# Token rows summed on TensorE instead of VectorE in a one-core PEER layer kernel

## The chip, the cores and the metric

One core of a Trainium2 chip runs the whole kernel. The metric is the device time of one launch in microseconds, the median of several runs.

## The reference, cut to what matters

128 context tokens and 512 latent tokens pass through one layer: projection, short convolution, attention, gated merge, output projection, LayerNorm, and then the PEER mixer, in which each token picks 128 of 16,384 experts:

```
u2 = x * (1 + sc2) + sh2                                   # x: after the first LayerNorm
experts, gates = top-16 of 16x16 sums, for 8 heads         # 128 experts per token
a = gelu(einsum('tkd,td->tk', expert_u[experts], u2))      # one dot product per expert
y = einsum('tk,tkd->td', gates * a, expert_v[experts])     # weighted sum of 128 value rows
out = layer_norm(ALPHA * x + ga2 * y)
```

All is float32; a row of either expert table has 1024 elements (4 KB).

## The kernel before, in words

The 640 tokens are five tiles of 128: tile 0 is the context, tiles 1 to 4 the latents. They are ranked in the order 0, 1, 3, 4, 2 (`ORDER`).

**Two ways to the experts.** Tiles 3 and 4 are "dense": TensorE multiplies them with every row of both tables. The tables come as 256 loads of 512 KB through a ring of four buffers, issued by SyncE: 64 loads for scores (`expert_scores`), 64 for values (`expert_values`), then again 64 and 64. Between the first scores and the first values lies the gate stage: 32 batches, in each of which VectorE builds one-hot matrices (`hot`, L1528, L1533), TensorE multiplies them (`place`, L764) and VectorE multiplies the product into the scores (`gate_products`, L1541).
Tiles 0, 1 and 2 are "gathered": GpSimd issues indirect DMAs, each of which brings one row for each of the tile's 128 tokens (512 KB) into one of eight buffers. `fetch` (L502 to L510) copies four numbers (L505) and issues four gathers (L510). Rows of `expert_u` go to `UR`, and VectorE takes dot products (L1257, two operands in SBUF); rows of `expert_v` are added by VectorE to a sum in PSUM (L1492, one operand in SBUF), one instruction of 1024 columns per row and token tile, 128 a tile.

**Stages.** After attention comes `section(1)`: eight merge units (L794, L797, L804, L806), then for each latent tile the output projection (L829), VectorE's LayerNorm (L1403 to L1412) and the transposes (L818), then the 16 query projections (L860) with the key scores (L848). VectorE does 128 value rows of tile 0 in between: 14 after each merge unit, 2 after each LayerNorm, 2 in each ranking step (`MERGE_ROWS`, `NORM_ROWS`, `RANK_ROWS`). Then follow the first 64 score loads. Beside them VectorE ranks and routes tiles 3, 4 and 2, with 13 of the 16 groups of eight dot products of tile 1 in between (`DOTS_AFTER`), and finishes tile 0 (`begin_finish(0)`, `end_finish(0)`). The gate stage begins when the 64 loads are scored and VectorE is there. After it come the last three groups of tile 1, `route(2)`, two groups of tile 2, and from load 100 of the ring on 112 "row pairs": one value row of tile 1 and one dot product of tile 2. Last are 16 value rows of tile 1, `finish(1)`, and the 128 value rows of tile 2, alternately in `UR` and `VR`, with `finish(3)` and `finish(4)` ahead of the last 24 of them, and `finish(2)`.

**Order.** Each engine runs its own list in order and waits on semaphores; nothing is reordered. SyncE, before it issues ring load 132, waits until the first 128 loads are used up, and issues seven loads (three rows of parameters and x1 of four tiles) ahead of the ring.

Of the kernel before, what the change touches and what calls it, by code (L numbers as in the profile page):

```python
# [25 lines left out]
P = 128  # L26
# [28 lines left out]
LAG = 2  # L55

# [81 lines left out]
def backbone(nc, x_prompt, x_sample, xT, ck_T, cache_v, c_T, w_ada, b_ada, w_in, convw_T, w_branch,  # L138
# [10 lines left out]
    with ExitStack() as ctx:  # L149
# [57 lines left out]
        VR = [UR] + [[at(26624 + 1024 * i, D) for i in range(GROUP)]] * (TILES - 1)  # L207
        U2B = [at(47104, D), at(44032, D), at(25600, D)]
        X1B = [at(1024, D)] + [at(37888 + 1024 * (e - 1), D) for e in range(1, TILES)]
        PRM2 = [[at(2048 + 1024 * i, D) for i in range(3)], [at(34816 + 1024 * i, D) for i in range(3)]]  # L210
# [33 lines left out]
        RIGHT_HIGH = [buf[:, :, 0:CTX] for buf in (Aq, Bk)]  # L244

# [62 lines left out]
        product, lifted = sem("product"), sem("lifted")  # L308

# [46 lines left out]
        def all_stored(eng):  # L356

            eng.wait_ge(store_out[0], 80)
            eng.wait_ge(store_out[1], 48)

# [17 lines left out]
        def _(sp):  # L378
# [49 lines left out]
            def load_norm(s):  # L428
                for dst, src in zip(PRM2[s], (mods_d[s:s + 1, 5 * D:6 * D], ln2_g[0:1, :], ln2_b[0:1, :])):
                    sp.dma_start(dst, src.partition_broadcast(P)).then_inc(prm2_in, 16)  # L430
# [9 lines left out]
            for n in range(STREAM):  # L440
                if n == RING:
                    sp.wait_ge(q_done, 4 * TILES)
                    all_stored(sp)
                    load_x1(0)
                    load_norm(0)
                if n == KEYHALF:
                    store_y(0)
                    sp.wait_ge(placed, BATCHES)
                if n == 2 * KEYHALF + RING:
                    sp.wait_ge(ring_out, 2 * KEYHALF)  # L450
                    load_norm(1)
                    for e in ORDER[1:]:
                        load_x1(e)
                if n >= RING:
# [15 lines left out]
        def _(pool):  # L470
# [31 lines left out]
            def fetch(side, table, b0, source, slots):  # L502
# [5 lines left out]
                for b in range(b0, b0 + 4):  # L508
                    land = (u_land, v_land)[side][b]
                    pool.indirect_dma_start(slots[b], None, table[0], bass.IndirectOffsetOnAxis(  # L510
                        ap=NUM[side][:, b:b + 1], axis=0)).then_inc(land, 16)

            def last_values():

                e = GATHERED - 1
                pool.wait_ge(u_free, HK * GATHERED + GROUP)
                with pool.Fori(0, GROUPS // 2) as g:
                    for k in range(4):
                        first, b0 = 2 * GROUP * g + 4 * k, 4 * (k % 2)
                        pool.wait_ge(v_free, 2 * GROUP * g + (HK * e + 4 * k - 4))  # L520
                        fetch(k // 2, expert_v, b0, EID[e % 2][:, bass.ds(first, 4)], UR if k < 2 else VR[e])

            def stretch(n, u=None, v=None):

                with pool.Fori(0, n) as g:
                    for b0 in (0, 4):
                        if v:
                            e, g0 = v
                            pool.wait_ge(v_free, GROUP * g + (HK * e + GROUP * g0 + b0 + 4))
                            fetch(1, expert_v, b0, EID[e % 2][:, bass.ds(GROUP * g + (GROUP * g0 + b0), 4)], VR[e])  # L530
                        if u:
                            e, g0 = u
                            pool.wait_ge(u_free, GROUP * g + (HK * e + GROUP * g0 + b0 + 4))
                            fetch(0, expert_u, b0, EID[e % 2][:, bass.ds(GROUP * g + (GROUP * g0 + b0), 4)], UR)
# [27 lines left out]
            routed(2)  # L562
            pool.dma_start(U2B[2], u2_d[2 * P:3 * P, :]).then_inc(late_u2_in, 16)
# [4 lines left out]
            last_values()  # L568
# [3 lines left out]
        def _(pe):  # L572
# [151 lines left out]
            def expert_scores(m):  # L724
# [4 lines left out]
                elif m >= 4:  # L729
                    pe.wait_ge(dgelu_out, m - 3)  # L730
                elif m >= 2:
# [51 lines left out]

            def section(s):
# [36 lines left out]

                for e in tiles:
# [9 lines left out]
                    if e > tiles[0]:  # L832
                        turn_u2(e - 1)
# [18 lines left out]
                for i in range(4 * tiles[0], 4 * tiles[-1] + 4):  # L852
# [12 lines left out]
                    if i > 4 * tiles[0]:  # L865
                        key_scores(i - 1)
                key_scores(4 * tiles[-1] + 3)
# [11 lines left out]
            for i in range(BATCHES):  # L879
                place(i)  # L880
            for n in range(KEYHALF):
# [811 lines left out]
```

## Time and profile before

| | us |
|---|---|
| median of 3 runs | 2172.23 (2171.87 to 2173.9) |
| profiled execution, its own time | 2182.75 |
| its span | 2180.9 |
| PE busy | 1791.1 (82%) |
| VectorE busy | 1502.8 (69%) |
| GpSimd busy | 935.3 (43%) |
| DMA, mean over the span | 307 GB/s |

The page cuts the span into 40 slices. The DMA queues moved 276 to 390 GB/s in most of the first half, 161, 1 and 218 GB/s in the three slices about the gate stage, and 403 to 410 GB/s from about 1470 us to 2070 us. The page's chain of work that ended last gives 32% of the span to PE, 22% to DMA and 19% to VectorE. All offsets are microseconds from the span's start. An fp32 matmul is recorded as two instructions.

### The profile page before, as it was taken

To read this page: it belongs to the slowest core of one execution; us is meant where nothing else is said; L and a number is where in the kernel's file an instruction comes from. 1 tells how busy PE (TensorE), PEld (TensorE's weight loads), DVE (VectorE), ACT (ScalarE), POOL (GpSimd) and SP (SyncE) were. 2 spreads that over 40 slices of the span, in tenths; PEclk is the share of its full clock that TensorE was granted. 3 is DMA by queue.
4 is the path that set the end of the run, shared out by engine and by line. 5 is a ranking of instruction groups with operands and counts; after the bars stand their busy time and mean duration, and the time that the engine had idled before them with its cause. 6 is when DMAs were issued, how large, how long until landed. Compare 5 with 4: busy or idle time off the path is not lost.

```text
span 2180.9 us, 22124 instructions
## 1 busy us (share of the span) xinstructions
PE 1791.1 (82%) x7634; PEld 1188.3 (54%) x7634; DVE 1502.8 (69%) x2739; ACT 285.9 (13%) x754; POOL 935.3 (43%) x996
## 2 busy tenths in 40 slices
PE   3878799989999849999999758999799999998000
PEld 1557644356544325998888654444488884443000
DVE  1121376789678768989997997736566675568998
ACT  0020010046300000111011472000000000000000
POOL 1020017567545542035555203146556655546662
PEclk8889899989998979999999999999899999999555
DMA  8776548888899997049989405689999999999994
GB/s 366 316 281 267 212 143 290 279 319 296 290 366 328 338 336 276 24 164 340 363 327 391 161 1 218 244 322 410 409 409 409 409 409 409 409 403 410 409 369 166
DMA packets 166675, 670.15 MB, mean 307 GB/s; under 512 B 19340, under 2 KB 19468, under 8 KB 160940
## 3 DMA queue, kind: packets, MB, share of 16 engines
q0 software_dynamic: 112480, 410.79, 50.6%
q1 hardware_dynamic: 50352, 245.91, 29.0%
q10 hardware_dynamic: 3744, 12.14, 1.6%
q8 instruction: 61, 1.00, 0.2%
q14 instruction: 38, 0.31, 0.0%
HBM read 659.27 MB, written 7.39 MB: 306 GB/s over the span
## 4 chain that ended last, share of the span: by engine, by line
PE 32%; DMA 22%; DVE 19%; issue 15%; POOL 10%; ACT 0%; POOLq 0%; SPq 0%; DVEq 0%; ACTq 0%
PE psum L780 10%; DMA arena<-in_expert_u_dram,arena 10%; DVE psum L1492 10%; PE psum L739 9%; POOL arena L510 8%; DMA arena<-in_expert_v_dram,arena 6%; PE psum L860 5%; PE psum L605 2%; PE psum L829 2%; DVE arena L1528 2%; DMA arena<-in_expert_uT_dram 2%; POOL arena L505 1%; DMA arena<-in_w_in_dram 1%; DVE arena L1257 1%; DMA arena<-in_xT_dram 1%
## 5 line engine op out<-in xcount | busy, mean ns | idle before, releaser
L1257 DVE CUSTOM_DVE_ANT_0 arena<-arena 128x1024 f32<-128x1024 f32 x384 | 463.0, 1227 | 277.1 <-DMA arena<-in_expert_u_dram,arena 256.0
L1492 DVE SCALAR_TENSOR_TENSOR psum<-arena,psum 128x1024 f32<-128x1024 f32 x381 | 490.0, 1286 | 90.2 <-DMA arena<-in_expert_v_dram,arena 68.1
L510 POOL DMA_INDIRECT arena<-in_expert_u_dram,arena x384 | 451.3, 1175 | 168.8 <-issue 111.7
L739 PE MATMUL psum<-arena 128*128 128x256 f32 x2048 | 446.4, 381 | 16.5 <-DMA arena<-in_expert_uT_dram 16.5
L780 PE MATMUL psum<-arena 128*128 128x512 f32 x1024 | 441.6, 594 | 3.6 <-DMA arena<-in_expert_v_dram 3.6
L510 POOL DMA_INDIRECT arena<-in_expert_v_dram,arena x384 | 370.2, 964 | 169.6 <-issue 96.3
L739 PEld LDWEIGHTS psum<-arena 128*128 128x128 f32 x2048 | 391.0, 191 | 71.3 <-issue 17.7
L780 PEld LDWEIGHTS psum<-arena 128*128 128x128 f32 x1024 | 195.1, 191 | 248.9 <-issue 248.8
L505 POOL COPY arena<-arena 128x4 uint32 (+1 forms) x192 | 82.1, 428 | 545.8 <-DVE arena L1257 236.6
L860 PE MATMUL psum<-arena 128*128 128x128 f32 x1280 | 152.7, 281 | 4.9 <-issue 3.2
L860 PEld LDWEIGHTS psum<-arena 128*128 128x128 f32 x1280 | 150.6, 198 | 5.7 <-issue 5.0
L617 PE MATMUL psum<-arena 128*128 128x512 f32 x320 | 140.9, 602 | 5.0 <-ACT arena L934 5.0
L1084 ACT ACTIVATE arena<-psum 128x512 f32<-128x512 f32 x64 | 38.3, 598 | 577.6 <-PE psum L739 438.7
L829 PE MATMUL psum<-arena 128*128 128x512 f32 x160 | 74.1, 624 | 43.6 <-DVE arena L1392 35.9
L617 PEld LDWEIGHTS psum<-arena 128*128 128x128 f32 x320 | 61.7, 194 | 83.2 <-issue 77.4
L764 PE MATMUL psum<-arena 128*128 128x128 f32 x512 | 66.1, 284 | 41.9 <-ACT arena L1092 39.4
L764 PEld LDWEIGHTS psum<-arena 128*128 128x128 f32 x512 | 61.1, 196 | 47.1 <-issue 47.1
L1528 DVE TENSOR_TENSOR arena<-arena 128x1024 f32<-128x1024 f32 x64 | 75.9, 1236 | 3.7 <-issue 3.7
L829 PEld LDWEIGHTS psum<-arena 128*128 128x128 f32 x160 | 31.8, 201 | 83.8 <-issue 47.0
L794 PE MATMUL psum<-arena 128*128 128x128 f32 (+1 forms) x256 | 72.0, 434 | 1.1 <-ACT arena L974 0.7
L1177 DVE TENSOR_TENSOR arena<-arena,psum 2x512 f32<-2x512 f32 x12 | 8.1, 676 | 93.3 <-PE psum L588 93.3
L797 PE MATMUL psum<-arena 128*128 128x128 f32 (+1 forms) x256 | 71.8, 434 | 0.0
(164 smaller groups left out, 1515.1 us busy)
## 6 DMA issues: line engine op xcount, KB each, us to landing
arena<-in_expert_uT_dram SPq DMA_DIRECT2D x128, 512.0 KB
arena<-in_expert_v_dram SPq DMA_DIRECT2D x128, 512.0 KB
arena<-in_w_in_dram SPq DMA_DIRECT2D x16, 2048.0 KB, 9.3
arena<-in_w_ada_dram SPq DMA_DIRECT2D x12, 2048.0 KB, 12.5
arena<-in_w_query_dram SPq DMA_DIRECT2D x8, 2048.0 KB, 12.9
arena<-in_w_in_dram SPq DMA_DIRECT2D x16, 512.0 KB, 6.7
arena<-in_w_o_dram SPq DMA_DIRECT2D x4, 2048.0 KB, 10.5
arena<-in_expert_u_dram,arena POOLq DMA_INDIRECT x384
```

The source lines that it names most:

```text
L505: pool.tensor_copy(NUM[side][:, own], source).then_inc(num_ready, 1)
L510: pool.indirect_dma_start(slots[b], None, table[0], bass.IndirectOffsetOnAxis(ap=NUM[side][:, b:b + 1], axis=0)).then_inc(land, 16)
L617: mm = pe.matmul(bank(i % 2), w[:, k, c * P:(c + 1) * P], UT[:, k, CTX:NT], start=k == 0, stop=k == KD - 1)
L739: mm = pe.matmul(b[:, i * DTOK:(i + 1) * DTOK], RINGS[n % RING][:, k * P:(k + 1) * P], UT[:, k, NT - DTOK:NT], start=k == 0, stop=k == KD - 1)
L764: mm = pe.matmul(bank(2 * (i % 2) + t // 4)[:, t % 4 * NKEYS:(t % 4 + 1) * NKEYS], HOT_J[i % 2][:, t, :], HOT_I[i % 2][:, t, :], start=Tru ...
L780: mm = pe.matmul(bank(2 + 2 * d + hf), own, RINGS[load % RING][:, hf * HALF:(hf + 1) * HALF], start=n == 0, stop=n == NKEYS - 1)
L794: pe.matmul(bank(0)[:, 0:n_tok], wc[:, k, :], UT[:, k, tok], start=k == 0, stop=k == KD - 1)
L829: mm = pe.matmul(bank(2 * (e % 2) + hf), MT[s][:, k, loc], w[:, k, :], start=k == 0, stop=k == KD - 1)
L860: mm = pe.matmul(bank(i % 2)[:, c * P:(c + 1) * P], w[:, k, c * P:(c + 1) * P], UT[:, k, e * P:(e + 1) * P], start=k == 0, stop=k == KD - 1)
L1257: dve.tensor_tensor_reduce(UR[b], UR[b], U2B[e], 1.0, 0.0, ALU.mult, ALU.add, DOT[:, b:b + 1]).then_inc(u_free, 1)
L1492: dve.scalar_tensor_tensor(YS, row, weight, YS, ALU.mult, ALU.add).then_inc(v_free, 1)
L1528: dve.tensor_tensor(dst[i % 2], keys.to_broadcast(full), IOTA.unsqueeze(1).to_broadcast(full), ALU.is_equal).then_inc(done, 1)
```

## The change

For tiles 0 and 2 the gathers go by token: one gather brings the 128 value rows of one token, one row to a partition. TensorE contracts over the 128 partitions. Four tokens (a "round", 32 rounds a tile) are multiplied side by side in four 32-column strips of the array; the stationary operand is 32 columns wide and zero but for the column of the token, which GpSimd writes (`columns`). The picks and weights are transposed by TensorE (`rank_numbers`, `rank_weights`) and copied out by ScalarE, so that each round has its four tokens side by side. Tile 1 keeps VectorE's sum, and all dot products stay as they are.

Tile 0's rounds: 8 in `section(1)` (two after each output projection of tiles 2, 3 and 4, and two among the query projections), 16 in the gate stage (two in each three batches, batches 0 to 22), and 8 after every second ring load of the first values. Tile 2's 32 rounds come after the last ring load. All 16 groups of tile 1's dot products now stand ahead of the gate stage; tile 0 is finished at row pair 56.

```diff
+                for r in range(FRONT_ROUNDS):          # front_rounds, GpSimd, after rank_out 2, zero_set 1
+                    if r >= 2:
+                        pool.wait_ge(summed, r - 1)
+                    fetch_round(0, r, ROUND * r)
+                    columns(0, r, ROUND * r)
+            def columns(t, r, first):
+                i = 2 * (r % 4)
+                weights = BY_PICK[2 * t][1][:, bass.ds(first, ROUND)].rearrange("p (a b) -> p a b", b=2)
+                pool.tensor_copy(columns_of(t, r)[:, i:i + 2, QUAD - 1:3 * QUAD - 1:QUAD], weights).then_inc(cols_ready, 1)
+            def gate_rounds():
+                pool.wait_ge(zero_set, 2)
+                for r in range(FRONT_ROUNDS, FRONT_ROUNDS + 4):
+                    if r < FRONT_ROUNDS + 2:
+                        pool.wait_ge(u_free, 2 * HK + 4 * (r - FRONT_ROUNDS) + 4)
+                    else:
+                        pool.wait_ge(summed, r - 1)
+                    fetch_round(0, r, ROUND * r)
+                    columns(0, r, ROUND * r)
...
+            def last_rounds():
+                pool.wait_ge(rank_out, 3)
+                for r in range(4):
...
+                    fetch_round(1, r, ROUND * r)
+                pool.wait_ge(rank_out, 4)
+                pool.wait_ge(zero_set, 3)
+                for r in range(4):
+                    columns(1, r, ROUND * r)
+                with pool.Fori(1, ROUNDS // 4) as g:
+                    for r in range(4):
+                        pool.wait_ge(summed, 4 * g + (ROUNDS + r - 3))
+                        fetch_round(1, r, 4 * ROUND * g + ROUND * r)
+                        columns(1, r, 4 * ROUND * g + ROUND * r)
...
             stretch(GROUPS - 1, u=(0, 1))
-            pool.wait_ge(u_free, HK + GROUP)
-            stretch(GROUPS, v=(0, 0))
-            pool.wait_ge(v_free, HK + GROUP)
+            front_rounds()
             routed(1)
+            pool.wait_ge(summed, FRONT_ROUNDS)
             stretch(GROUPS, u=(1, 0))
+            gate_rounds()
             routed(2)
...
-            last_values()
+            last_rounds()
...
+            def sum_round(t, r):
+                slots, lands, b0, turns = round_slots(t, r)
...
+                pe.wait_ge(cols_ready, ROUNDS * t + r + 1)
+                for j in range(ROUND):
+                    pe.wait_ge(lands[b0 + j], 16 * turns)
+                cols, i = columns_of(t, r), 2 * (r % 4)
+                for hf in range(2):
+                    for j in range(ROUND):
+                        first = QUAD * (j % 2) + QUAD - 1 - r
+                        mm = pe.matmul(bank((6 if t == 0 else 0) + hf)[QUAD * j:QUAD * (j + 1), :],
+                                       cols[:, i + j // 2, first:first + QUAD],
+                                       slots[b0 + j][:, hf * HALF:(hf + 1) * HALF],
+                                       start=r == 0, stop=r == ROUNDS - 1, tile_position=(0, QUAD * j))
+                mm.then_inc(summed, 1)
...
             for i in range(BATCHES):
                 place(i)
+                if i in GATE_AT:
+                    sum_round(0, GATE_AT[i])
             for n in range(KEYHALF):
                 expert_values(n)
+                if n in STREAM_AT:
+                    sum_round(0, STREAM_AT[n])
...
             for n in range(KEYHALF, NKEYS):
                 expert_values(n)
+                if n == WEIGHTS_AT:
+                    rank_weights(1)
+            for r in range(ROUNDS):
+                sum_round(1, r)
...
-                if n == FINISH_AT:                      # VectorE, the loop of ranking and routing
-                    begin_finish(0)
...
-            end_finish(0)
+            groups(1, g, GROUPS)
+            dve.wait_ge(q_done, 4 * TILES)
+            zero_columns(COLUMNS[1])
             gates()
-            groups(1, g, GROUPS)
...
-            last_values(0, LAST_ROWS)
             finish(3)
             finish(4)
-            last_values(LAST_ROWS, HK)
             finish(2)
...
-DOTS_AFTER = {3: 1, 5: 1, 7: 1, 9: 1, 11: 1, 13: 1, 15: 1, 17: 1, 19: 1, 20: 1, 21: 1, 22: 1, 23: 1}
+DOTS_AFTER = {3: 1, 5: 1, 7: 1, 9: 1, 11: 1, 13: 1, 15: 1, 17: 1, 18: 1, 19: 1, 20: 1, 21: 1, 22: 1, 23: 1}
+FRONT_ROUNDS = 8
+FRONT_AT = {5: 6, 7: 7}
+GATE_AT = {i: FRONT_ROUNDS + n for n, i in enumerate(i for i in range(BATCHES) if i % 3 != 2 and i < 24)}
+STREAM_AT = {2 * n: FRONT_ROUNDS + len(GATE_AT) + n for n in range(ROUNDS - FRONT_ROUNDS - len(GATE_AT))}
```

On SyncE the seven loads ahead of ring load 132 become four (parameters and x1 of tile 0), and ahead of ring load 192 stand the store of tile 0's result and six loads; one more comes ahead of load 208.

## Rows read from the trace of the kernel before

**Rows 1.** Busy time by stage: stretch, its length, each engine, clock, DMA, GB/s
```profile
573.60:756.40 182.80, 173.49 (x384) 75.17 (x384) 133.55 (x116) 12.33 (x12) 95.11 (x119) 0.95 0.93 335
...
993.20:1219.20 226.00, 223.80 (x1032) 196.08 (x1031) 196.34 (x554) 29.70 (x45) 124.18 (x114) 0.99 0.96 359
1219.20:1327.20 108.00, 66.12 (x512) 61.11 (x512) 106.39 (x127) 79.10 (x347) 0.91 (x1) 0.98 0.05 19
...
1455.50:1929.50 474.00, 459.63 (x1577) 300.39 (x1577) 289.26 (x381) 19.14 (x32) 270.74 (x286) 0.99 1.02 405
1929.50:2009.40 79.90, 79.88 (x187) 35.05 (x185) 59.38 (x54) 1.79 (x3) 48.91 (x60) 1.00 1.02 406
2009.40:2126.00 116.60, 0.00 (x0) 0.00 (x0) 107.90 (x88) 0.20 (x1) 80.07 (x101) 0.52 1.01 390
```
**Rows 2.** TensorE's timeline in the section: start, length, line, idle time ahead and releaser
```profile
594.31 7.03 PE L794 MATMUL psum<-arena 128*128 128x512 f32 x16
614.91 7.03 PE L794 MATMUL psum<-arena 128*128 128x512 f32 x16
...
792.21 29.26 PE L829 MATMUL psum<-arena 128*128 128x512 f32 x64 [35.89 <-DVE arena L1392]
...
854.49 7.41 PE L860 MATMUL psum<-arena 128*128 128x128 f32 x64 [0.44 <-DVE arena L1403]
```
**Rows 3.** DMA issues of the page: queue, count, size, median time to landing
```profile
arena<-in_w_o_dram SPq DMA_DIRECT2D x4, 2048.0 KB, 10.5
...
arena<-u_d POOLq DMA_DIRECT2D x2, 512.0 KB, 3.8
```
**Rows 4.** TensorE's timeline at the start: eight matmuls in 32-column strips
```profile
30.07 1.92 PE L580 MATMUL psum<-arena 128*32 128x512 f32 x16 [1.89 <-DMA arena<-in_w_ada_dram]
```
**Rows 5.** GpSimd's timeline, where tile 1's gathers begin
```profile
940.81 0.18 POOL L505 COPY arena<-arena 128x4 uint32 x1 [68.58 <-DVE arena L1377]
```
**Rows 6.** VectorE's timeline about the gate stage, and one group of dots apart
```profile
1219.19 2.38 DVE L1528 TENSOR_TENSOR arena<-arena 128x1024 f32<-128x1024 f32 x2 [3.66 <-issue]
...
1341.87 1.22 DVE L1257 CUSTOM_DVE_ANT_0 arena<-arena 128x1024 f32<-128x1024 f32 x1 [1.49 <-DMA arena<-in_expert_u_dram,arena]
...
1361.42 1.23 DVE L1257 CUSTOM_DVE_ANT_0 arena<-arena 128x1024 f32<-128x1024 f32 x1 [0.22 <-DMA arena<-in_expert_u_dram,arena]
```
**Rows 7.** Timelines inside the gate stage: two batches of TensorE, then VectorE
```profile
1255.08 2.02 PE L764 MATMUL psum<-arena 128*128 128x128 f32 x16 [1.31 <-ACT arena L1092]
1258.41 1.35 PE L764 MATMUL psum<-arena 128*128 128x128 f32 x10 [1.31 <-ACT arena L1092]
1252.46 2.36 DVE L1528 TENSOR_TENSOR arena<-arena 128x1024 f32<-128x1024 f32 x2
```
**Rows 8.** GpSimd's timeline: two neighbouring fetches in the tail
```profile
2015.18 0.19 POOL L505 COPY arena<-arena 128x4 uint32 x1
...
2020.89 0.19 POOL L505 COPY arena<-arena 128x4 uint32 x1
```
**Rows 9.** A fetch beside dot products: GpSimd's timeline, and VectorE's then
```profile
984.02 1.01 POOL L505 COPY arena<-arena 128x4 uint32 x1 [2.80 <-DVE arena L1257]
...
987.28 1.97 POOL L510 DMA_INDIRECT arena<-in_expert_u_dram,arena  x1 [0.30 <-issue]
...
991.76 0.19 POOL L505 COPY arena<-arena 128x4 uint32 x1
984.91 1.22 DVE L1257 CUSTOM_DVE_ANT_0 arena<-arena 128x1024 f32<-128x1024 f32 x1
```
**Rows 10.** TensorE's timeline over the ring loads after the gate stage
```profile
1330.82 221.67 PE L780 MATMUL psum<-arena 128*128 128x512 f32 x512 [3.63 <-DMA arena<-in_expert_v_dram]
...
1580.67 208.98 PE L739 MATMUL psum<-arena 128*128 128x256 f32 x960 [14.37 <-DMA arena<-in_expert_uT_dram]
1789.49 219.90 PE L780 MATMUL psum<-arena 128*128 128x512 f32 x512
```
**Rows 11.** VectorE's timeline, first instruction of the last finish
```profile
2169.85 1.23 DVE L1457 TENSOR_TENSOR psum<-psum,arena 128x1024 f32<-128x1024 f32 x1
```

More of the change, by code:

```diff
@@ L450, in _ @@
                     sp.wait_ge(ring_out, 2 * KEYHALF)
+                    load_norm(0)
+                    load_x1(0)
+                if n == STORE_AT:
+                    store_y(0)
                     load_norm(1)
-                    for e in ORDER[1:]:
+                    for e in ORDER[2:]:
                         load_x1(e)
+                if n == STORE_AT + 16:
+                    sp.wait_ge(y_out, 16)
+                    load_x1(ORDER[1])
                 if n >= RING:
@@ L499, in _, with fetch @@
             pool.dma_start(new_k[0, 0].rearrange("t h d -> t (h d)"), KTOK).then_inc(cache_out, 16)
-            def fetch(side, table, b0, source, slots):
+            def fetch(side, table, b0, source, slots, lands):
                 own = slice(b0, b0 + 4)
@@ L508, in fetch @@
                 for b in range(b0, b0 + 4):
-                    land = (u_land, v_land)[side][b]
                     pool.indirect_dma_start(slots[b], None, table[0], bass.IndirectOffsetOnAxis(
[L511 to L521, printed above, removed]
+                        ap=NUM[side][:, b:b + 1], axis=0)).then_inc(lands[b], 16)
@@ new lines, in fetch_round @@
+            def fetch_round(t, r, first):
+                slots, lands, b0, _ = round_slots(t, r)
+                numbers = BY_PICK[2 * t][0]
+                fetch(0 if slots is UR else 1, expert_v, b0, numbers[:, bass.ds(first, ROUND)], slots, lands)
+            def columns(t, r, first):
+                i = 2 * (r % 4)
+                weights = BY_PICK[2 * t][1][:, bass.ds(first, ROUND)].rearrange("p (a b) -> p a b", b=2)
+                pool.tensor_copy(columns_of(t, r)[:, i:i + 2, QUAD - 1:3 * QUAD - 1:QUAD], weights).then_inc(cols_ready, 1)
@@ new lines, in front_rounds @@
+            def front_rounds():
+                pool.wait_ge(rank_out, 2)
+                pool.wait_ge(zero_set, 1)
+                for r in range(FRONT_ROUNDS):
[12 more added lines that the diff above has]
+                    columns(0, r, ROUND * r)
+                with pool.Fori(FRONT_ROUNDS // 4 + 1, ROUNDS // 4) as g:
+                    for r in range(4):
+                        pool.wait_ge(summed, 4 * g + (r - 1))
+                        fetch_round(0, FRONT_ROUNDS + r, 4 * ROUND * g + ROUND * r)
+                        columns(0, FRONT_ROUNDS + r, 4 * ROUND * g + ROUND * r)
@@ L528, in stretch @@
                             e, g0 = v
[L529 to L530 removed]
+                            pool.wait_ge(v_free, GROUP * g + (GROUP * g0 + b0 + 4))
+                            fetch(1, expert_v, b0, NUMBERS[e][:, bass.ds(GROUP * g + (GROUP * g0 + b0), 4)], VR, v_land)
                         if u:
@@ L533, in stretch @@
                             pool.wait_ge(u_free, GROUP * g + (HK * e + GROUP * g0 + b0 + 4))
-                            fetch(0, expert_u, b0, EID[e % 2][:, bass.ds(GROUP * g + (GROUP * g0 + b0), 4)], UR)
+                            fetch(0, expert_u, b0, NUMBERS[e][:, bass.ds(GROUP * g + (GROUP * g0 + b0), 4)], UR, u_land)
             def routed(e):
@@ L832, in section @@
                     if e > tiles[0]:
+                        for r in range(2 * (e - 2), 2 * (e - 1)):
+                            sum_round(0, r)
                         turn_u2(e - 1)
@@ L1623 @@
 PARTS = len(ROUTE_AT) - 1
-PICKS_OF = [ROUTE_AT[-1] - (1 if e in DENSE else 0) for e in range(TILES)]
+PICKS_OF = [ROUTE_AT[-1] + {0: 1, 1: 0, 2: 1, 3: -1, 4: -1}[e] for e in range(TILES)]
 PICKED = {e: sum(PICKS_OF[a] for a in ORDER[:n + 1]) for n, e in enumerate(ORDER)}
```

160 lines of the change are left out of this document (109 added, 51 removed).

## The prediction, made before the changed kernel was run

> **What bounds the kernel now.** I read the table by stage first, then TensorE's timeline, then the timelines of the engines that it waits for. Times are offsets in the profiled span of 2180.9 us. In the merge part (573.6 to 756.4) TensorE is busy 173.5 of 182.8 us; then it stands idle 35.9 us before the output projections, released by VectorE's merge, because VectorE is working off value rows [rows 1, 2]. From 993.2 to 1219.2 it scores without a gap. The gate stage (1219.2 to 1327.2) is the one stage in which DMA rests (19 GB/s): VectorE is busy 106.4 of 108 us, a batch takes 3.33 us, and TensorE has 1.31 us free in each [rows 1, 7]. Then TensorE is the pace again: from 1330.8 to 2009.4 it consumes 192 ring loads at about 3.46 us each and waits only once, 14.4 us, at the seven inserted loads [rows 10]. DMA moves 405 GB/s beside it, but TensorE is never short of the ring otherwise. Only the last 171.5 us belong to VectorE's value rows. So the kernel is a chain: section, 64 loads, gate stage, 192 loads, tail. Each part of the change is priced by what it does to that chain.
>
> **Section.** Units of the merge stand 20.60 us apart where nothing holds them [rows 2], so eight end at 573.6 + 164.8 = 738.4. The first output weights are issued when the last gates are through, at 731.5, and land 10.5 us later [rows 3]: the output projections start at 742, not at 792.2, 50 us earlier. Beside them now stand six rounds. A round is eight matmuls of 512 columns in four strips; the trace has exactly that at its start, 1.92 us for the eight [rows 4]. One alone, unpacked, would be 0.86 us (221.7 us over 256 [rows 10]), eight 6.9 us; I take 1.92, the same shape. Queries then start at 742 + 62.3 + 6 x 1.92 = 815.8 against 854.5, and the scoring at 815.8 + 138.7 + 2 x 1.92 = 958.3 against 993.2: 35 us earlier. The gathers of these rounds have 14 us of projection ahead of each pair and cost nothing here. TensorE would have scored its 64 loads at 958.3 + 226 = 1184.
>
> **VectorE ahead of the gate stage.** This is where I see most of the 35 us lost. VectorE was ready 3.66 us before TensorE, at 1215.5 [rows 6]; it was the co-limiter already. Routing of tile 1 moves with the key scores, so its gathers start about 37 us earlier, at 904 instead of 940.8 [rows 5]. Out go about 8 us of finish(0) (the last finish with its store is 11.05 us [rows 11]). In come three groups of eight dots that before lay behind the gate stage, under the ring loads. A group costs at least its own instructions, 8 x 1.15 = 9.3 us, and at most the 19.55 us at which they follow each other when gathers are late [rows 6]. I take 13 for the one inside the loop, where a routing step hides some of its gathers, and 17.5 for each of the last two, which have nothing beside them: 1215.5 - 37 - 8 + 13 + 35 = 1218.5 (bounds 1198 and 1229). With the zeroing of the columns the gate stage starts at 1219, where it started before. The section's gain is used up.
>
> **Gate stage.** TensorE's 16 rounds add 31 us to an engine that has 32 x 1.31 = 42 us free, so its own time would just fit. The gathers don't. GpSimd needs 5.71 us for four gathers when nothing disturbs it [rows 8], and the columns are one more copy with its dispatch, about 0.25 us: 5.96 us a round, while three batches (10 us) ask for two rounds. Sixteen rounds are 95 us, nothing is fetched ahead (GpSimd first waits for the zeroed columns at the stage's start), the last round lands 3.8 us after its issue [rows 3] and is summed in 1.9, and nine batches follow it (30 us): 95.4 + 0.5 + 3.8 + 1.9 + 30 - 3 = 128.6 us. That is the lower bound with the rounds in place.
> And GpSimd will be disturbed. Beside dot products with two operands in SBUF the copy took 1.01 instead of 0.19 us, a gather 1.97 instead of 0.95, and the fetch 7.74 instead of 5.71 us [rows 8, 9]: about 0.45 us for each of its instructions, up to 0.5 in other fetches. VectorE's one-hot instructions also read two operands in SBUF, and they fill 2.9 of each 3.33 us [rows 7]. With T the time of two rounds and 8.8 us of such instructions in it, T = 11.9 + 12 x 0.5 x 8.8 / T gives T = 15.3. Eight pairs are 123 us; with the same ends the stage is 123 + 0.5 + 3.8 + 1.9 + 30 - 3 = 156, against 108. I take 155. TensorE waits in its list for the landing, place(i+1) is queued behind, VectorE waits for that, and it works off as GpSimd catches up. The ring starts at 1374 instead of 1327.2.
> The Trainium skill ("SBUF — State Buffer", the section "Who interferes with whom") says that a VectorE instruction with two SBUF inputs contends with a GpSimd instruction that reads SBUF, and that the lock is held for the whole instruction, while it infers that descriptor generation isn't stalled by tensor_tensor. The trace agrees with the first on the copy (1.01 against 0.19) but shows the gathers stretched too, if under another two-input instruction. By the page's inference the stage would take some 130 us; that is the second rival.
>
> **Ring loads.** From the stage's end to the last load it was 682.2 us. Added: eight rounds, 15.4 us, and about 3 us of waits for their gathers. The one wait of 14.4 us behind seven inserted loads shrinks with four; but six loads and a store now stand ahead of load 192, behind which the four buffers run dry again. I take +3 for both together (-9 to +12). The row pairs keep their distance from the stage's end; they ended near 1930 and have 80 us of room before TensorE's end [rows 1]. T = 1374 + 682.2 + 15.4 + 3 + 3 = 2078.
>
> **Tail.** Before, VectorE had already taken tile 2's value rows from 1930 on, beside the last ring loads. Now all rounds are queued behind the last load; only four rounds (16 buffers) are fetched ahead, and from 1985 to 2078 the gathers stand still. Then GpSimd issues 28 rounds: 28 x 5.96 = 166.9, or 143 if it could keep up with 410 GB/s (2.1 MB each). With 1.9 for the first round, 3.8 for the last landing, 3.8 for the last sum (TensorE's clock is at 0.52 there now, the 1.2 GHz level [rows 1]) and 11.05 for finish and store: 187.5 us, against 171.5. finish(1), (3) and (4) are hidden. End: 2078 + 187.5 = 2265.5.
>
> **The sum.** 2265.5 - 2180.9 = +84.6: section -35, VectorE ahead of the gate +35, gate +47, ring +21.4, tail +16. The profiled execution took 2182.75 us, 1.85 over its span, and the median is 0.9952 of it: (2265.5 + 1.85) x 0.9952 = 2256 us.
>
> **Rivals.**
> 1. Faster. TensorE's work fits into time that it has, DMA rests in the gate stage, and GpSimd keeps pace: gate stage at TensorE's 1184 and still 108 us, tail at DMA's rate (163.6). 1184 + 108 + 682.2 + 15.4 + 3 + 163.6 = 2156, a median of about 2148. For it: 19 GB/s in the stage, and 36 us of idle TensorE in the section. Against it: 5.71 us a fetch. It decides where start and length of the gate stage together stay under 1292.6 (with my tail); with 108 us the stage must begin by 1184. Chance 0.09.
> 2. The gathers aren't slowed by VectorE's one-hot instructions: stage 129 us, 26 us less, 2230. Chance 0.15.
> 3. VectorE isn't late: ring and dots overlap better once TensorE runs ahead, the gate stage starts between 1184 and 1195, 30 us less: 2226 (with the second, 2200). Chance 0.14.
> 4. Longer: each gather waits for a whole one-hot instruction and the two round buffers give no overlap, so 9.6 us a round: 154 instead of 123 us, 2287; or strips that run one after another (6.9 us a round, which rows 4 speak against). Chance 0.10.
> 5. It comes out even: parts of the second and third with a tail at DMA's rate; within 0.2%. Chance 0.03.
> My own case has 0.49, and alone 2235 to 2280. The range over all is 2190 to 2290. A difference under 0.2% can't be told from none here. Faster 0.09, same 0.03, slower 0.88.
>
> **What would show it.** Output projections near 742 without the 35.9 us wait; a round of about 1.9 us; L1257 right up to the start of the gate stage near 1219, with waits on gathers of expert_u; a gate stage of 155 us in which TensorE waits for expert_v gathers, a fetch taking 7 us or more; two short waits on the ring instead of one; after the last ring load, rounds every 6 us with DMA under 370 GB/s. I am wrong if the gate stage stays under 115 us or starts by 1190, or if the rounds of the tail come every 5.1 us.

## The result, and the profile after

The changed kernel takes 2270.7 us, the median of 4 runs (2269.4 to 2271.8), against 2173.1 us of the kernel before beside it (2171.9 to 2179.3): a ratio of 1.044, 95% interval 1.042 to 1.046. It is slower by about 98 us. The profiled execution has a span of 2269.1 us.

First the stages of the kernel after, in the columns of [rows 1] (stretch, its length, then the busy time of PE, its weight loads, VectorE, ScalarE and GpSimd, granted clock, DMA share, GB/s): merge, first scores, gate stage, ring loads up to the last row pair, ring loads behind it, and the last tile's rounds.

```profile
577.07:744.70 167.63, 165.52 (x386) 73.17 (x386) 21.62 (x27) 11.03 (x11) 0.69 (x1) 1.00 0.28 95
953.00:1178.00 225.00, 221.87 (x1032) 194.97 (x1031) 196.56 (x576) 26.43 (x41) 132.50 (x118) 1.00 0.94 357
1216.00:1372.00 156.00, 106.99 (x768) 71.63 (x768) 107.24 (x128) 78.51 (x346) 100.27 (x108) 0.87 0.73 243
1460.00:1997.00 537.00, 515.74 (x1700) 324.98 (x1699) 321.46 (x435) 24.72 (x39) 290.12 (x307) 0.98 1.00 395
1997.00:2081.00 84.00, 84.00 (x198) 36.96 (x196) 26.63 (x27) 1.88 (x3) 28.87 (x38) 1.00 0.81 319
2110.00:2269.00 159.00, 80.63 (x412) 15.85 (x404) 7.53 (x10) 0.20 (x1) 98.23 (x143) 0.65 0.89 327
```

The merge is shorter than in [rows 1] and free of VectorE (21.6 us busy, not 133.6). The gate stage is 156 us long instead of 108 for the same 107 us of VectorE, and the tail is a stage in which neither TensorE nor GpSimd is busy throughout. TensorE's timeline through the section, which answers to [rows 2], and GpSimd's first gathers of tile 1 [rows 5]:

```profile
738.54 3.60 PE L918 MATMUL psum<-arena 128*128 128x512 f32 x8
744.25 0.48 PE L869 MATMUL psum<-arena 128*128 128x128 f32 x1 [2.11 <-DVE arena L1548]
744.74 29.17 PE L944 MATMUL psum<-arena 128*128 128x512 f32 x64
773.84 3.64 PE L890 MATMUL psum<-arena 128*32 128x512 f32 x32
...
817.72 7.31 PE L977 MATMUL psum<-arena 128*128 128x128 f32 x64
```
```profile
907.49 0.19 POOL L538 COPY arena<-arena 128x4 uint32 x1 [80.11 <-DVE arena L1533]
```

The wait of 35.89 us is gone, a pair of rounds takes 3.64 us, and the scores start at 953.0, 40 us earlier than before. Then VectorE's timeline ahead of the gate stage, and TensorE's in it ([rows 6, 7]):

```profile
1212.95 1.22 DVE L1409 CUSTOM_DVE_ANT_0 arena<-arena 128x1024 f32<-128x1024 f32 x1
...
1215.78 2.29 DVE L1673 TENSOR_TENSOR arena<-arena 128x1024 f32<-128x1024 f32 x2
```
```profile
1218.17 3.76 PE L846 MATMUL psum<-arena 128*128 128x128 f32 x16 [43.30 <-DVE arena L1673]
1228.12 3.64 PE L890 MATMUL psum<-arena 128*32 128x512 f32 x16 [6.20 <-DMA arena<-in_expert_v_dram,arena]
1231.69 2.36 PE L846 MATMUL psum<-arena 128*128 128x128 f32 x16
1235.38 1.93 PE L890 MATMUL psum<-arena 128*32 128x512 f32 x16 [1.33 <-DMA arena<-in_expert_v_dram,arena]
1237.23 3.84 PE L846 MATMUL psum<-arena 128*128 128x128 f32 x32
1243.28 1.92 PE L890 MATMUL psum<-arena 128*32 128x512 f32 x16 [2.20 <-DMA arena<-in_expert_v_dram,arena]
```

VectorE is in dot products until 1214.2, so TensorE stands idle 43.3 us. In the stage 13 of the 16 rounds wait for their gathers, and two rounds take 15 us (1228.12 to 1243.28). The waits of the stage (total, times, longest):

```profile
DVE arena L1686 <- PE psum L846: 48.8, 14, 8.7
...
PE psum L846 <- DVE arena L1673: 43.3, 1, 43.3
PE psum L890 <- DMA arena<-in_expert_v_dram,arena: 37.2, 13, 6.2
```

VectorE was busy 106.4 of 108 us before; now it waits 48.8 us for TensorE, which waits 37.2 us for gathers. The stage is 48 us longer. The ring on TensorE's timeline ([rows 10]), and the last rounds:

```profile
1375.22 5.37 PE L862 MATMUL psum<-arena 128*128 128x512 f32 x8 [3.27 <-DMA arena<-in_expert_v_dram]
...
1633.83 140.70 PE L821 MATMUL psum<-arena 128*128 128x256 f32 x640 [6.60 <-DMA arena<-in_expert_uT_dram]
...
1858.52 219.17 PE L862 MATMUL psum<-arena 128*128 128x512 f32 x504 [14.19 <-DMA arena<-in_expert_v_dram]
...
2081.17 7.08 PE L890 MATMUL psum<-arena 128*32 128x512 f32 x64
...
2131.42 3.64 PE L890 MATMUL psum<-arena 128*32 128x512 f32 x16 [3.58 <-DMA arena<-in_expert_v_dram,arena]
2137.05 3.52 PE L890 MATMUL psum<-arena 128*32 128x512 f32 x16 [1.98 <-DMA arena<-in_expert_v_dram,arena]
```

There are two waits on the ring (6.60 and 14.19 us) instead of one. Behind the last load GpSimd begins a round's four gathers every 5.83 us, and nearly every round waits for them.

### The profile page after: what moved, and what is told of

Read it like the earlier page. It is cut to its first block, busy times and chain, and to the rows that moved or that the text cites. A ratio compares the mean times of both kernels' runs of the same rounds, so it can differ in the third digit from the quotient of the medians.

```text
span 2269.1 us, 23861 instructions
## 1 busy us (share of the span) xinstructions
PE 1957.6 (86%) x8662; PEld 1225.6 (54%) x8662; DVE 1178.9 (52%) x2488; ACT 287.5 (13%) x759; POOL 973.2 (43%) x1060
## 4 chain that ended last, share of the span: by engine, by line
PE 40%; DMA 20%; issue 14%; POOL 14%; DVE 11%; ACT 1%; POOLq 0%; SPq 0%; DVEq 0%; ACTq 0%
PE psum L862 15%; POOL arena L542 11%; DMA arena<-in_expert_u_dram,arena 11%; DMA arena<-in_expert_v_dram,arena 4%; PE psum L890 3%; PE psum L906 3%; DVE arena L1409 3%; PE psum L909 3%; PE psum L944 3%; PE psum L977 3%; PE psum L821 2%; PE psum L685 2%; POOL arena L538 2%; PE psum L918 1%; PE psum L916 1%
## 5 line engine op out<-in xcount | busy, mean ns | idle before, releaser
L862 PE MATMUL psum<-arena 128*128 128x512 f32 x1024 | 446.6, 598 | 17.5 <-DMA arena<-in_expert_v_dram 17.5
L542 POOL DMA_INDIRECT arena<-in_expert_v_dram,arena x384 | 387.9, 1010 | 169.3 <-issue 90.3
L821 PEld LDWEIGHTS psum<-arena 128*128 128x128 f32 x2048 | 390.4, 191 | 61.6 <-issue 7.5
L862 PEld LDWEIGHTS psum<-arena 128*128 128x128 f32 x1024 | 195.1, 192 | 267.2 <-issue 267.2
L890 PE MATMUL psum<-arena 128*32 128x512 f32 x1024 | 167.6, 787 | 121.9 <-DMA arena<-in_expert_v_dram,arena 116.2
L1651 DVE SCALAR_TENSOR_TENSOR psum<-arena,psum 128x1024 f32<-128x1024 f32 x127 | 163.0, 1283 | 12.1 <-DMA arena<-in_expert_v_dram,arena 11.5
L890 PEld LDWEIGHTS psum<-arena 128*32 128x32 f32 x1024 | 35.7, 128 | 233.4 <-issue 222.7
L977 PEld LDWEIGHTS psum<-arena 128*128 128x128 f32 x1280 | 147.2, 195 | 3.3 <-issue 3.3
L846 PE MATMUL psum<-arena 128*128 128x128 f32 x512 | 67.0, 289 | 52.7 <-DVE arena L1673 43.3
L1545 DVE TENSOR_TENSOR arena<-arena,psum 128x256 f32<-128x256 f32 (+1 forms) x16 | 13.1, 822 | 181.9 <-PE psum L918 181.9
L697 PEld LDWEIGHTS psum<-arena 128*128 128x128 f32 x320 | 61.2, 192 | 81.2 <-issue 76.7
L846 PEld LDWEIGHTS psum<-arena 128*128 128x128 f32 x512 | 62.5, 201 | 72.5 <-issue 70.0
L1613 DVE TENSOR_TENSOR psum<-psum,arena 128x1024 f32<-128x1024 f32 x4 | 4.9, 1228 | 158.7 <-PE psum L890 158.7
```

Of the source, the lines that this page charges most:

```text
L697: mm = pe.matmul(bank(i % 2), w[:, k, c * P:(c + 1) * P], UT[:, k, CTX:NT], start=k == 0, stop=k == KD - 1)
L821: mm = pe.matmul(b[:, i * DTOK:(i + 1) * DTOK], RINGS[n % RING][:, k * P:(k + 1) * P], UT[:, k, NT - DTOK:NT], start=k == 0, stop=k == KD - 1)
L846: mm = pe.matmul(bank(2 * (i % 2) + t // 4)[:, t % 4 * NKEYS:(t % 4 + 1) * NKEYS], HOT_J[i % 2][:, t, :], HOT_I[i % 2][:, t, :], start=Tru ...
L862: mm = pe.matmul(bank(2 + 2 * d + hf), own, RINGS[load % RING][:, hf * HALF:(hf + 1) * HALF], start=n == 0, stop=n == NKEYS - 1)
L890: mm = pe.matmul(bank((6 if t == 0 else 0) + hf)[QUAD * j:QUAD * (j + 1), :], cols[:, i + j // 2, first:first + QUAD], slots[b0 + j][:, hf ...
L977: mm = pe.matmul(bank(i % 2)[:, c * P:(c + 1) * P], w[:, k, c * P:(c + 1) * P], UT[:, k, e * P:(e + 1) * P], start=k == 0, stop=k == KD - 1)
```

## The experiments

Times are medians; "after" is 2270.7 us. Ratios are to the kernel before, with their 95% interval. The table has TensorE's start of the gate stage and the issue of the first ring load, which closes it, each from one profiled execution. Runs whose code is the same up to the gate start it anywhere from 1208.9 (e1) to 1227.2 (e10), so a start says nothing of an edit unless it moves by far more; the lengths are what is compared.

| run | stage starts | first ring load | stage |
|---|---|---|---|
| after | 1218.2 | 1372.0 | 153.8 |
| e1, no rounds | 1208.9 | 1314.8 | 105.9 |
| e2, 10 rounds, every third batch | 1214.0 | 1320.0 | 106.0 |
| e3, 16 rounds, no gathers | 1218.2 | 1325.8 | 107.6 |
| e4, 16 rounds, gathers undisturbed | 1221.0 | 1365.4 | 144.4 |
| e10, 16 rounds, every second batch | 1227.2 | 1356.0 | 128.8 |
| e11, as e10, gathers undisturbed | 1218.3 | 1333.0 | 114.7 |

**e1: no round in the gate stage.** All 24 move into the ring.

```diff
-GATE_AT = {i: FRONT_ROUNDS + n for n, i in enumerate(i for i in range(BATCHES) if i % 3 != 2 and i < 24)}
+GATE_AT = {}
```


> The changed kernel with none of tile 0's rounds in the gate stage: all 24 that are left follow the ring loads 0, 2, ... 46 of the first values. Theory (the gate stage is stretched by gathers that TensorE waits for): the stage falls from 156 to 108-112 us, the ring loads grow by 16 x 1.92 = 31 us, in sum 2270.7 - 46 + 31 = about 2255 us, ratio to before 1.037. Rival (TensorE's own sums, 31 us, stretch the stage): stage falls by 31 and the ring grows by 31, 2271 us. Rival (the stage is longer for another reason, such as VectorE slowed by transfers): stage stays near 150, 2300 us.

Measured 2309.8 us, ratio 1.063 (1.059 to 1.066), where about 2255 was expected: a miss. The stage did fall to 105.9 us, so the gate term was right; but the moved rounds cost more than they had saved. TensorE's timeline in the second scores:

```profile
1671.19 85.24 PE L821 MATMUL psum<-arena 128*128 128x256 f32 x384 [44.95 <-ACT arena L1234]
```

By the program, GpSimd may not fetch tile 2's rows of `expert_u` (`pool.wait_ge(summed, ROUNDS)`), nor VectorE begin its row pairs (`y0_kept`), before tile 0's last round is summed, and that now stands behind ring load 46. VectorE waits up to 129.7 us for a gather there, and TensorE waits for VectorE by way of ScalarE, 53.3 us in all. A round in the ring isn't priced by its 1.92 us alone, but by what stands behind the last one.

**e2: ten rounds at every third batch, fourteen in the ring.**

```diff
-GATE_AT = {i: FRONT_ROUNDS + n for n, i in enumerate(i for i in range(BATCHES) if i % 3 != 2 and i < 24)}
+GATE_AT = {i: FRONT_ROUNDS + n for n, i in enumerate(i for i in range(BATCHES) if i % 3 == 2)}
```


> The changed kernel with ten rounds in the gate stage instead of 16, one in each three batches (10 us apart, more than one fetch needs), and 14 instead of 8 among the ring loads. Theory: TensorE never waits for a landing for long, the stage is 110-116 us, ring +6 x 1.92 = 11.5 us: 2270.7 - 43 + 11.5 = about 2239 us. Rival (TensorE's sums are the cost): the stage loses 6/16 of its 48 us, 138 us, in sum 2264 us.

Measured 2239.3 us, ratio 1.031 (1.027 to 1.035), as expected; the stage was even shorter than the 110 to 116 us that were expected. TensorE's groups over the stage (busy, mean ns, idle ahead):

```profile
L846 PE MATMUL psum<-arena 128*128 128x128 f32 x505 | 65.1, 283 | 20.7 <-ACT arena L1242 20.7
L890 PE MATMUL psum<-arena 128*32 128x512 f32 x160 | 19.2, 598 | 0.6 <-DMA arena<-in_expert_v_dram,arena 0.6
```

Ten rounds wait 0.6 us for their gathers in all and cost the stage nothing (106.0 us against 105.9 without rounds). TensorE does have room; the gathers can't follow rounds that come more often.

**e3: sixteen rounds without their gathers.** The 64 gathers of the gate stage's rounds are left out; TensorE sums what lies in the buffers.

```diff
-                    fetch_round(0, r, ROUND * r)
                     columns(0, r, ROUND * r)
```


> The changed kernel with the 64 gathers of the 16 rounds of the gate stage left out (TensorE multiplies what lies in the buffers); sums, columns and their places stay. It does 64 gathers less work. Theory: with nothing to wait for, 31 us of sums fit into TensorE's free time, the stage is 108-112 us, in sum 2270.7 - 46 = about 2225 us. Rival (TensorE's sums are the cost): the stage stays above 135 us, 2250 us or more.

Measured 2228.3 us, ratio 1.025 (1.021 to 1.029). The stage lasts 107.6 us with all sixteen sums. Against the kernel after that is 46 us less, of the 48 that e1 lacks: the extra time is the gathers, not TensorE's work. The run doesn't tell issue, transfer and waiting for buffers apart.

**e4: the same gathers, undisturbed.** The comparison's second operand is kept in PSUM, so VectorE's long instructions no longer read two operands in SBUF.

```diff
+                    dve.tensor_copy(IOTA_HIGH, IOTA).then_inc(iota_kept, 1)
...
-keys.to_broadcast(full), IOTA.unsqueeze(1).to_broadcast(full),
+keys.to_broadcast(full), IOTA_HIGH.unsqueeze(1).to_broadcast(full),
```


> The changed kernel with the iota operand of the one-hot comparisons read from PSUM instead of SBUF, so that these VectorE instructions have one operand in SBUF. Theory (GpSimd is held off while VectorE reads two operands in SBUF): a fetch falls from 7-8 us to about 6 us, the gate stage from 156 to 130-135 us, in sum about 2246 us. Rival (gathers are slow by themselves, or by DMA): the stage stays at 156 us, 2271 us; if VectorE gets slower with PSUM, more.

Measured 2263.4 us, ratio 1.040 (1.037 to 1.042), where about 2246 was expected. GpSimd's gathers in the stage, shortest, median and longest in ns, in the kernel after and in e4:

```profile
L542 POOL DMA_INDIRECT arena<-in_expert_v_dram,arena x62: 941/966/1998, 1220.8 to 1337.0; - x62
```
```profile
L544 POOL DMA_INDIRECT arena<-in_expert_v_dram,arena x67: 941/946/1325, 1221.9 to 1339.3; - x67
```
```profile
POOL arena L540 <- PE psum L892: 15.4, 10, 2.5
```

The last row is of e4's waits on GpSimd. The disturbance is real and the edit takes most of it away: the longest gather falls from 1998 to 1325 ns. But the stage loses 9 us, not the 26 that the prediction's rival gave it. GpSimd now waits 15.4 us for TensorE's sums, against 6.7 us in the kernel after over the same stretch. With two buffers for rounds, GpSimd may not begin round r+2 before round r is summed, and that sum waits for a landing (4.2 to 6.9 us behind the issue, 5.7 in the median), for the batch in front of it in TensorE's list, and for 1.9 to 3.6 us of its own. This loop gives 7.05 us a round (15 distances, 1228.96 to 1334.76), against 7.64 in the kernel after (1228.12 to 1342.74), while undisturbed issue alone would be 5.9; the 15.4 us are 1.0 us a round. A loop with more buffers was not tried.

**e10: sixteen rounds, one after every second batch.** The same number as after, spread over all 32.

```diff
+GATE_AT = {i: FRONT_ROUNDS + n for n, i in enumerate(i for i in range(BATCHES) if i % 2 == 1)}
```


> Sixteen of the context's rounds stay in the gate stage, but one after every second strip over all 32 strips, not two in three of the first 24. In the changed kernel the sixteen rounds stood 7.64 us apart and the last eight strips without a round took 3.33 us each, 149 of the stage's 156 us. Theory A (the stage lasts as long as the rounds' loop of two buffers, 7.64 us each, so spreading only hides the eight bare strips in it): 16 x 7.64 = 122 us and some 3 us ahead and behind, ring start at 1341 instead of 1372, end 31 us earlier: 2240 us. Theory B (the bursts of two rounds in three strips were the trouble, and with 6.66 us of strips per round the loop hides): stage 108 us, ring start 1324, end 2222 us. Rival C (VectorE is no longer waiting, so its two-operand instructions hold GpSimd longer, a round costs 9 to 10 us): stage 150 us or more, end 2262 us or later.

Measured 2251.7 us, ratio 1.033 (1.029 to 1.036); the profiled execution, 2256.7 us of span, began the stage 9 us late. The stage is 128.8 us: nearer to theory A (about 125) than to B (108), and the whole is 12 us over A's 2240. GpSimd's gathers in the stage:

```profile
L542 POOL DMA_INDIRECT arena<-in_expert_v_dram,arena x58: 945/1278/1897, 1226.8 to 1339.7; - x58
```

Rounds stand 8.0 us apart (13 distances, 1237.17 to 1340.90): VectorE now fills the time that it had waited, and its instructions disturb the gathers (median 1278 ns instead of 966). In e11, where one operand is in PSUM, the median at the same spacing is 947 ns. With even spacing the disturbance costs 14 us (128.8 against 114.7 in e11), in bursts 9 (153.8 against 144.4). So the disturbance and the loop act together, and with sixteen rounds the stage comes within 9 us of the empty one only where they are evenly spaced and undisturbed.

**e7: tile 1's last dot products behind the gate stage**, as in the kernel before; with the gate stage empty as in e1, and with `STREAM_AT` begun at load 16. The group that the kernel after has in the loop of ranking moves too (`DOTS_AFTER` without step 18, not shown), so it is three groups.

```diff
-            groups(1, g, GROUPS)
             dve.wait_ge(q_done, 4 * TILES)
             zero_columns(COLUMNS[1])
             gates()
+            groups(1, g, GROUPS)
```


> The changed kernel with the last three groups of tile 1's dot products behind the gate stage as in the kernel before (and, since the buffers are then not free, with no rounds in the gate stage and 24 rounds among the ring loads 16 to 62). Only the start of the gate stage is looked at. Theory (the three groups hold the stage back): it starts when TensorE has scored its 64 loads, at 1175-1180, instead of 1215.8. Rival (VectorE is late by itself): 1200 or later. The end is later than that of the changed kernel, about 2330, since row pairs start later and the second scores wait for them.

A single run took 2314.2 us. VectorE's timeline where the gate stage begins:

```profile
1172.53 2.36 DVE L1673 TENSOR_TENSOR arena<-arena 128x1024 f32<-128x1024 f32 x2 [2.09 <-PE psum L821]
```

It starts at 1172.5, 43 us earlier than in the kernel after and 34 us earlier than in e1 (1206.5), whose gate stage is empty too, and it is VectorE that waits, 2.1 us, for TensorE. The three groups ahead of the gate are what used up the section's gain. The end is late by e1's wait, here 91.1 us in one piece.

**e5: tile 2's value rows on VectorE again**, as before.

```diff
...
+                    dve.scalar_tensor_tensor(YS, row, weight, YS, ALU.mult, ALU.add).then_inc(v_free, 1)
...
```


> The changed kernel with tile 2's value rows back on VectorE, fetched and placed as in the kernel before; tile 0 stays on TensorE. Theory (the rounds of the tail wait in TensorE's list until the ring is through, though their rows could come from 1996 on): from the end of the row pairs (1996 in the changed kernel) to the end it takes the 251 us of the kernel before: 2248 in the profile, about 2249 us, 21 less than the changed kernel. Rival (the tail is no dearer than VectorE's was): 2265-2275 us.

Measured 2249.2 us (2244.0 to 2260.2), ratio 1.033 (1.030 to 1.037), as expected: about 21 us are the last tile's move to TensorE, near the 16 of the prediction.

**e6: the last tile's rounds between the last 18 loads.**

```diff
-NUMBERS_AT, WEIGHTS_AT, STORE_AT = 24, 126, 3 * KEYHALF
+NUMBERS_AT, WEIGHTS_AT, STORE_AT = 24, 108, 3 * KEYHALF
+SUM_AT = {n: n - 110 for n in range(110, NKEYS)}
...
+                if n in SUM_AT:
+                    sum_round(1, SUM_AT[n])
```


> The changed kernel with tile 2's weights transposed after value load 108 instead of 126 and one of its rounds after each of the last 18 ring loads (110 to 127); 14 rounds are left for the end. Theory (place in TensorE's list, not TensorE's time, is what the tail costs): from about 2021 on GpSimd issues without a pause, 28 rounds at 5.83 us, then 3.8 + 3.6 + 11: end at about 2205, 2207 us, 64 less. Rival (DMA is the limit, so that ring loads and rounds only share it): the last 18 loads and 28 rounds are 68 MB, 166 us at 410 GB/s, nearly the same; if the ring is starved and TensorE waits for it in order, 2230-2250 us.

Measured 2233.7 us, ratio 1.027 (1.024 to 1.031): 37 us gained, 27 fewer than the theory gave and inside the rival's 2230 to 2250. TensorE's timeline, and two rows of GpSimd's:

```profile
2039.72 3.64 PE L890 MATMUL psum<-arena 128*32 128x512 f32 x16 [19.73 <-POOL arena L555]
2043.29 4.04 PE L862 MATMUL psum<-arena 128*128 128x512 f32 x8
...
2110.71 1.92 PE L890 MATMUL psum<-arena 128*32 128x512 f32 x16 [0.83 <-DMA arena<-in_expert_v_dram,arena]
2112.56 3.70 PE L862 MATMUL psum<-arena 128*128 128x512 f32 x8
2117.09 1.92 PE L890 MATMUL psum<-arena 128*32 128x512 f32 x16 [0.83 <-DMA arena<-in_expert_v_dram,arena]
```
```profile
2015.80 0.20 POOL L538 COPY arena<-arena 128x4 uint32<-128x4 uint32 x1
...
2039.41 0.55 POOL L555 COPY arena<-arena 128x4 f32<-128x4 f32 x4
```

TensorE waits 19.7 us for the first columns. GpSimd is done with the row pairs' gathers at 2015.8; from there to 2039.4 it issues the gathers of tile 2's first four rounds, and only then does it write the columns of all four (`last_rounds`). So this wait comes from the order of GpSimd's list; columns behind each round's own gathers were not tried. Later a load and a round take 6.4 us (2110.71 to 2117.09) where TensorE needs 5.5. They move 0.52 + 4 x 0.52 = 2.6 MB, and 2.6 MB in 6.4 us are 410 GB/s, the rate at which DMA stood beside the ring before ([rows 1]: 405 and 406).

**e8: the norm and residual loads spread over the ring**, one before every fourth load from 196 on, instead of six in a row.

```diff
+                if rest == 0 and 1 <= part <= 3:
...
+                if rest == 0 and 4 <= part <= 7:
```


> The changed kernel with the loads that stand ahead of ring load 192 and 208 spread, one ahead of each fourth ring load from 196 on. Theory (seven transfers in a row starve the ring for 14.2 us): that wait goes or falls under 3 us: about 2258 us, 12 less. Rival (the ring would be short of DMA anyway): the wait moves, 2268-2271 us.

Measured 2253.9 us, ratio 1.036 (1.032 to 1.040): 17 us gained, 12 were expected. TensorE's timeline:

```profile
1773.89 69.33 PE L823 MATMUL psum<-arena 128*128 128x256 f32 x320 [0.58 <-ACT arena L1236]
1843.06 117.33 PE L864 MATMUL psum<-arena 128*128 128x512 f32 x273
```

The wait of 14.19 us is gone, which is most of the gain.

**e9: ten rounds at every third batch, rounds between the last 14 loads, loads spread.** The edits of e2, e6 (from load 114) and e8 together; the line shown is the one that differs from theirs.

```diff
+SUM_AT = {n: n - 114 for n in range(114, NKEYS)}
```


> Three edits at once: ten rounds in the gate stage at every third strip, the last tile's rounds one after each of the last 14 loads of the ring, norm and residual loads spread over the ring. Alone they measured 31, 37 (with 18 loads) and 17 us under the changed kernel. Theory A (they add up): 2270.7 - 85 = 2186 us. Theory B (the last tile's gathers can't begin before GpSimd has issued the row pairs, and from there GpSimd needs 5.8 us for each of 32 rounds, or 6.4 where 0.52 MB of ring and 2.1 MB of gathers share 409 GB/s): with the ten rounds alone GpSimd was free for them at 2006; 7 us later by the spread loads, which delayed the pairs: 2013 + 14 x 6.4 + 18 x 5.8 + 4 = 2211 us. In B the between-sums and the spread loads buy less than alone, since both only moved the ring, and GpSimd ends last.

Measured 2209.8 us, ratio 1.014 (1.012 to 1.017): theory B, 1 us off; the gains don't add up (61 us together, 85 alone). GpSimd's timeline where it turns to the last tile's columns:

```profile
2016.11 0.94 POOL L544 DMA_INDIRECT arena<-in_expert_v_dram,arena  x1 [0.30 <-issue]
2017.05 0.55 POOL L557 COPY arena<-arena 128x4 f32<-128x4 f32 x4
2021.21 0.19 POOL L540 COPY arena<-arena 128x4 uint32 x1 [3.61 <-PE psum L892]
```

The columns stand behind four rounds' gathers here too (1992.65 to 2017.05). From 2021.2 on it takes 28 fetches until the last sum begins at 2193.6, 6.2 us for each. In the window 2045 to 2100 DMA is full and the clock up:

```profile
2045.00:2100.00 55.00, 50.56 (x226) 16.77 (x228) 6.21 (x9) 0.21 (x1) 37.98 (x54) 0.98 1.03 410
```

**e11: as e9, with e10's spacing and e4's operand.**


> The same as the run of three edits, but with sixteen rounds in the gate stage at every second strip instead of ten at every third, and with the comparison's index operand in PSUM, so that VectorE's instructions there read one operand of SBUF. Gate stage 16 x 6.66 = 107 us if the gathers are undisturbed and issue (5.9 us) is hidden behind two strips; eight rounds instead of fourteen are left for the ring, 6 x 1.92 = 11.5 us less. By theory A (edits add up) 2186 - 11 = 2175 us, about the kernel before (2173). By theory B (GpSimd's issue of the last 32 rounds from the end of the row pairs) 2211 - 11 = 2200 us, 27 us behind the kernel before.

Measured 2204.1 us, ratio 1.011 (1.009 to 1.014): theory B again, 4 us over it. It is the fastest of these versions, and still about 25 us slower than the kernel before, a little over 1% and clear of the noise. TensorE still waits 18.0 us for the first columns.

## Why the prediction was right, and where it wasn't

- **Direction and size.** 2256 was predicted and 2270.7 measured, within the range. In the trace the distance is smaller, an end at 2265.5 against 2269.1. The rest is the conversion from the profiled execution: before, the median was 0.9952 of it; after, the median stands 1.6 us above the span. The factor 0.9952 came from one profiled execution of the kernel before that lay 10 us above its own median, and says nothing of the kernel after.
- **Section.** Projections at 742 (744.7), queries at 815.8 (817.7), scoring at 958.3 (953.0): held, a gain of 40 instead of 35 us. A round is 1.92 us where the clock is up, as the strips of [rows 4] showed.
- **VectorE ahead of the gate.** Start of the gate at 1219, found at 1215.8 on VectorE. The cause is shown by e7. The last dots' groups ended 15.3, 14.5 and 13.6 us apart (by VectorE's copy behind each, L1414), where 17.5 was taken for each of the last two.
- **Gate stage.** 155 us, found 156. The size was right and the reason only half, so part of the match is luck: the prediction took the issue time of GpSimd, stretched by VectorE's operands, for the whole cost, 15.3 us for two rounds. Two rounds do take 15.3 us (2 x 7.64), but 6.7 us of the fifteen distances are GpSimd's waits for sums, which leaves 7.2 us of issue a round and not 7.65. e3 shows that it is the gathers; e4 shows that taking the disturbance away gives back 9 us, not 26; and e2, e10 and e11 show that distance between rounds matters as much. What was missed is the loop issue, landing, place, sum, issue with two round buffers, in which TensorE and GpSimd wait for each other. The landing itself was taken at 3.8 us, from another kind of transfer ([rows 3]); these gathers landed 5.7 us behind their issue in the median. Rival 2 (2230) would have been wrong even where its premise held: e4 is nearly that case, and took 2263.
- **Ring.** Added were 15.4 us of rounds and 3 + 3 of waits. From the first ring load's issue to the end of the last load it is 709.2 us (1372.0 to 2081.2), 5 more than the 704 forecast. The waits on the ring are 6.6 and 14.2 us, against one of 14.4 before: +6.4 where +3 was taken; the eight rounds in the ring show no wait for their gathers, where 3 us was taken. e8 takes the second ring wait away.
- **Tail.** 187.5 forecast, 187.9 found, with a round every 5.8 us by GpSimd's issue where 5.96 was taken. e5 gives 21 us for the move itself.
- **Rivals.** The faster case needed the gate stage to begin by 1184 and last 108 us. e7 has both, a start at 1175.0 and a length of 105.1 us (first ring load at 1280.1), but it moves all sixteen rounds and the dots behind the gate, and there TensorE waits 91 us more; e1 shows the same wait at 45 us. e2 has the length alone, without such a wait.
- **Why even e11 doesn't win.** The number of gathers is the same, 768 of 512 KB. Before, 128 of them ran under the merge and the norms; now 32 do, 64 lie in the gate stage and 32 in the ring, and the last tile's 128 come after all others on GpSimd. When VectorE begins the last dot of the row pairs tells how late the gathers of the last tile can start; the instruction's statistics before, after and in e11 (shortest, median and longest in ns, then first and last start in us):

```profile
L1257 DVE CUSTOM_DVE_ANT_0 arena<-arena x384: 1203/1222/1742, 320.3 to 1928.3; 128x1024 f32<-128x1024 f32 x192
```
```profile
L1409 DVE CUSTOM_DVE_ANT_0 arena<-arena x384: 1201/1222/5603, 320.3 to 1995.1; 128x1024 f32<-128x1024 f32 x192
```
```profile
L1415 DVE CUSTOM_DVE_ANT_0 arena<-arena x384: 1199/1222/1720, 316.4 to 1967.9; 128x1024 f32<-128x1024 f32 x192
```

In e11 it is 40 us later than before. The second values' loads begin 19 us later (1808.2 against 1789.5), which the eight rounds in the ring and the gate stage explain. The other 21 us have no run that isolates them and stay open; both kernels move about 409 GB/s in the second values up to there, so more bytes in the ring are a candidate. But of the 32 gathers more in the ring, 24 are made up for by the three groups that went ahead of the gate; the 8 that are left (4.2 MB) would be 10 us at 410 GB/s, half of it at most.

## What to carry to other kernels

Work that is moved to an engine with free time comes with its feed: price the loop of issue, landing, consumer and free buffer, against the distance at which the consumer asks, and count how many buffers are in the loop. Here the same sixteen rounds at a steady one in two cost the stage 25 us less than two in three with a rest behind (e10), and ten at one in three cost it nothing (e2). When edits each gain alone, look for the queue that all of them must still pass before adding the gains up.

## What the runs showed of the hardware

- The one-hot instruction with two operands in SBUF stretches GpSimd's indirect gathers up to 2.0 us; with one of the operands in PSUM they stay at 0.95 us in the median and the VectorE instruction is no slower (1215 ns in the median in e11, 1216 in the kernel after). The Trainium skill ("SBUF — State Buffer", the section "Who interferes with whom") infers that descriptor generation isn't stalled by tensor_tensor. Here the gather instructions are stretched beside it (median 1278 ns in e10 against 947 in e11), but each also reads its row numbers from SBUF, and no run here tells whether that read or the generation of descriptors is held up, so the inference isn't settled.
- A round of eight 512-column matmuls in four strips takes 1.92 us at the higher clock level (2.4 GHz), and 3.64 us at the lower (1.2 GHz): in the tail, where TensorE waits 2 to 5 us ahead of nearly every round, the granted clock is 0.65 in the mean, and in e9's window, with ring loads in between, 0.98.
- With sixteen rounds DMA moves 243 GB/s in the gate stage, well under the 410 GB/s that it moves beside the ring, and still 13 of the rounds wait. GpSimd's issue and the loop of two buffers limit them there, and not bandwidth.
